# Two contraction tiles per output at the end of three linears, and a last norm in two token halves

### What does this kernel compute?

```python
def first_block(...):
    for l in range(DEPTH):
        ...
        f = (jax.nn.silu(gate) * up) @ w_ffn_out[l]      # a_ffn_out
        x = x + rmsnorm(f, g_post_ffn[l])
        e = p[l] @ w_ple_up[l]                           # a_ple_up
        g = jax.nn.sigmoid(rmsnorm(x, g_ple_gate[l]) @ w_ple_gate[l])   # a_gate
        x = x + rmsnorm(e * g, g_ple_post[l])
...
def second_block(...):
    for l in range(DEPTH):
        ...
        x = x + 0.5 * _swiglu(h, ffn_post_w_gate[l], ffn_post_w_up[l], ffn_post_w_down[l])   # b_post_out
    return _rmsnorm(x, final_norm)                       # final
```

### Which lines change?

In `a_ffn_out` of both layers and in `b_post_out1`, the contraction tiles 20 and 21 are no longer taken one after the other over all outputs: for each output in turn both are taken, and the output is complete. `b_post_out1` does this twice, for tokens 0 to 255 and then 256 to 511; the residual sum, the squares, their sum, the root, the spread, the outputs and the stores of the final norm are made for each half. The second half takes the outputs in another order, so that the two banks that the norm writes come first. Behind `a_ffn_out`, two instead of three of the small products stand ahead of the sum of squares, GpSimd adds the squares ahead of the first gate unit's split, and ScalarE's casts of three gate units move.

```diff
+LAST_ORDER = (tuple(range(8)), (1, 5, 0, 2, 3, 4, 6, 7))
...
-        DIRECT = {"final": 5}
+        DIRECT = {"final": KT - 1}
...
+            for half in range(2):
+                for k in range(0, KT, 2):
+                    sp.wait_ge(y_ready, KT * half + k + 2)
+                    sp.dma_start(y_out[:, k:k + 2, HALF[half]], y[:, k:k + 2, HALF[half]]).then_inc(out_stored, 16)
...
                 gate = f"a_gate{l}"
                 u0 = lin[gate].u0
+                splits(u0)
+                add_squares(f"a_ffn_out{l}", 0, KT - 1)
                 splits(u0 + 1)
-                add_squares(f"a_ffn_out{l}", 0, KT - 1)
                 root(f"a_ffn_out{l}")
...
-            add_squares("final", 0, DIRECT["final"])
-            root("final")
+            for half in range(2):
+                add_squares("final", KT * half, KT * half + KT - 1)
+                root("final", half)
...
-                    if gate and k in (1, 5):
-                        after_unit(lin[f"a_ple_up{name[-1]}"], 0, k // 5)
+                    if gate and k == 5:
+                        after_unit(lin[f"a_ple_up{name[-1]}"], 0, 1)
...
-                ffn_out(f"a_ffn_out{l}", f"a_ffn_in{l}")
+                ffn_out(f"a_ffn_out{l}", f"a_ffn_in{l}", tail=2)
...
+                after_unit(lin[f"a_ffn_out{l}"], 0, FT - 2)
                 after_unit(lin[f"a_ffn_out{l}"], 0, FT - 1)
                 for n in range(4):
                     take_e(l, n)
+                after_unit(lin[f"a_ple_up{l}"], 0, 0)
...
+            for i in range(2 * KT):
+                act.wait_ge(x_ready, XR["b_post1"] + i + 1)
+                square("final", i, x[:, LAST_ORDER[i // KT][i % KT], HALF[i // KT]])
...
             for k in range(KT):
-                update(k)
-            rstd_ready("final")
+                last_sum(0, k)
             for k in range(KT):
...
+                if k == 4:
+                    variance("final", 0)
+                last_sum(1, k)
+            for k in range(KT):
+                if k == 3:
+                    variance("final", 1)
+                output(0, k)
+            for k in range(KT):
+                output(1, k)
...
+                pe.wait_ge(w_lo_ready, L.u0 + FT)
+                pe.wait_ge(mv_lo, L.m0 + FT)
+                if name == "b_post_out1":
+                    last_outputs(L)
+                    return
+                for n in range(8):
+                    for f in (FT - 2, FT - 1):
+                        last = three(banks[BACK[n]], (L.u0 + f) % RING, n, f % 4, False, f == FT - 1)
+                        if n == 7:
+                            last.then_inc(unit_done, 1)
+                    if n < 7:
+                        last.then_inc(out_done, 1)
...
+            def last_outputs(L):
+
+                for half in range(2):
+                    for j in range(KT):
+                        n = LAST_ORDER[half][j]
+                        if half:
+                            pe.wait_ge(x_ready, XR["b_post1"] + n + 1)
+                        for f in (FT - 2, FT - 1):
+                            last = three(banks[BACK[n]], (L.u0 + f) % RING, n, 4 + f % 4, False, f == FT - 1, half, half == 1)
+                        last.then_inc(last_out, 1)
+                        if half and j == 2:
+                            pe.wait_ge(x_ready, XR["b_post1"] + KT + 2)
+                            sum_squares("final", 0)
+                spread("final", 0)
+                sum_squares("final", 1)
+                spread("final", 1)
...
-                for n in range(3):
+                for n in range(2):
                     ple_tile(l, n)
                 sum_squares(f"a_ffn_out{l}")
-                ple_tile(l, 3)
+                for n in range(2, 4):
+                    ple_tile(l, n)
```

More of the change, by code:

```diff
@@ L196, in program @@
         mv_free, mixed_free = sem("mv_free"), sem("mixed_free")
-        out_done = sem("out_done")
+        out_done, last_out = sem("out_done"), sem("last_out")
         bank_free = sem("bank_free")
@@ L452, in program @@
         SPLIT_PRE = ["a_ffn_in0", "a_in1", "a_ffn_in1", "b_pre_in0"]
+        TWO_STEPS = SPLIT_POST + ["final"]
         SQUARES, SQ, USED, STEP, SUMS, n_sq, n_used, n_step, n_sums = {}, {}, {}, {}, {}, 0, 0, 0, 0
@@ L456, in program @@
                 parts = [(k, None) for k in range(SPLIT_FROM)] + [(k, h) for h in (0, 1) for k in range(SPLIT_FROM, KT)]
-            elif n in SPLIT_PRE:
+            elif n in SPLIT_PRE or n == "final":
                 parts = [(k, h) for h in (0, 1) for k in range(KT)]
@@ L462, in program @@
             n_sq += len(parts)
-            n_used += len(parts) - (2 if n in SPLIT_POST else 0)
-            n_step += 2 if n in SPLIT_POST else 1
-            n_sums += 2 if n in SPLIT_POST else n not in DIRECT
+            n_used += len(parts) - (2 if n in TWO_STEPS else 0)
+            n_step += 2 if n in TWO_STEPS else 1
+            n_sums += 2 if n in TWO_STEPS else n not in DIRECT
         def part(half):
@@ L473, in used @@
         def used(name, i):
-            return USED[name] + i - (name in SPLIT_POST and i > KT - 1)
+            return USED[name] + i - (name in TWO_STEPS and i > KT - 1)
         def sq_at(name, i):
@@ L495, in program @@
             XR[n] = n_xr
-            n_xr += 16 if n[0] == "a" and n[2] in "mp" else 8
+            n_xr += 16 if n[0] == "a" and n[2] in "mp" or n == "b_post1" else 8
         XIN = {"a_in1": "a_ple0", "b_pre_in0": "a_ple1", "b_pre_in1": "b_post0"}
@@ L544, in _ @@
                 load(u, u % RING).then_inc(w_loaded[u % RING], 16)
[L545 to L548, removed]
+            for half in range(2):
+                for k in range(0, KT, 2):
+                    sp.wait_ge(y_ready, KT * half + k + 2)
+                    sp.dma_start(y_out[:, k:k + 2, HALF[half]], y[:, k:k + 2, HALF[half]]).then_inc(out_stored, 16)
+            sp.wait_ge(out_stored, 16 * KT)
         @block.gpsimd
@@ L795, in square @@
                     ge(act, sq_used, USED[name] + min(i - 3, RING))
+                elif name == "final":
+                    if i % KT >= RING:
+                        act.wait_ge(sq_used, used(name, i - 3))
                 elif name not in SPLIT_PRE:
@@ L1254, in _ @@
                 ffn_out(f"b_post_out{l}", f"b_post_in{l}", tail=4 if l else 0)
-            for k in range(KT):
-                act.wait_ge(x_ready, XR["b_post1"] + k + 1)
-                square("final", k, x[:, k, :])
+            for i in range(2 * KT):
+                act.wait_ge(x_ready, XR["b_post1"] + i + 1)
+                square("final", i, x[:, LAST_ORDER[i // KT][i % KT], HALF[i // KT]])
         @block.vector
@@ L1965, in _, with last_sum, output @@
                 update = add_down(f"b_post_out{l}")
+            def last_sum(half, j):
+                at, k = HALF[half], LAST_ORDER[half][j]
+                dve.wait_ge(last_out, KT * half + j + 1)
+                nc.vector.scalar_tensor_tensor(out=x[:, k, at], in0=banks[BACK[k]][:, at], scalar=0.5,
+                                               in1=x[:, k, at], op0=ALU.mult, op1=ALU.add).then_inc(x_ready, 1)
+            def output(half, k):
+                at = HALF[half]
+                if k == 0:
+                    spread_ready("final", half)
+                nc.vector.scalar_tensor_tensor(out=y[:, k, at], in0=x[:, k, at], scalar=col("final", k),
+                                               in1=banks[STAT if half else BCAST][:, at], op0=ALU.mult,
+                                               op1=ALU.mult).then_inc(y_ready, 1)
@@ L1966, in _ @@
             for k in range(KT):
-                update(k)
-            rstd_ready("final")
+                last_sum(0, k)
             for k in range(KT):
-                nc.vector.scalar_tensor_tensor(out=y[:, k, :], in0=x[:, k, :], scalar=col("final", k),
-                                               in1=banks[BCAST][:, :], op0=ALU.mult,
-                                               op1=ALU.mult).then_inc(y_ready, 1)
+                if k == 4:
+                    variance("final", 0)
@@ L1975, in _, with three @@
+                last_sum(1, k)
[5 more added lines that the diff above has]
+                output(1, k)
         @block.tensor
         def _(pe):
-            def three(bank, slot, tile, k, first, last, half=None):
+            def three(bank, slot, tile, k, first, last, half=None, again=False):
                 hi, lo = w_hi[:, slot, tile * P:(tile + 1) * P], w_lo[:, slot, tile * P:(tile + 1) * P]
@@ L1980, in three @@
                 at = part(half)
-                nc.tensor.matmul(bank[:, at], hi, mvh[:, k, at], start=first, stop=False)
-                nc.tensor.matmul(bank[:, at], hi, mvl[:, k, at], start=False, stop=False)
-                return nc.tensor.matmul(bank[:, at], lo, mvh[:, k, at], start=False, stop=last)
+                nc.tensor.matmul(bank[:, at], hi, mvh[:, k, at], start=first, stop=False, skip_group_check=again)
```

(19 more changed lines are left out.)

### What does the profiler show before the change?

The page is one execution under the profiler, slowest core; times in us unless marked ns, Lnnn a source line. Parts: engine busy times, 40 slices in busy tenths (PEclk is TensorE's granted clock), DMA queues, the critical chain, the costliest instruction groups (busy, mean ns, idle before and its releaser), DMA issues.

```text
span 3381.1 us, 44218 instructions
## 1 busy us (share of the span) xinstructions
PE 3301.0 (98%) x16096; PEld 2730.6 (81%) x16096; DVE 1182.8 (35%) x1886; ACT 1170.4 (35%) x1848; POOL 1643.8 (49%) x902
## 2 busy tenths in 40 slices
PE   8999999999999999999999999999999999799998
PEld 6788888787788887888888778888888888588887
DVE  4534124445341144511445242124312433421133
ACT  4744222448442233422333432222322233232232
POOL 6725444567254445644456344444544453154443
PEclk9999999999999999999999999999999999899998
DMA  4112222231122222322222112222222222022221
GB/s 150 44 45 99 95 98 98 70 110 38 44 94 96 96 99 69 122 99 93 99 87 88 57 69 97 95 100 93 96 99 95 98 94 81 32 88 99 93 99 56
DMA packets 80800, 293.87 MB, mean 87 GB/s; under 512 B 8971, under 2 KB 9355, under 8 KB 80428
## 3 DMA queue, kind: packets, MB, share of 16 engines
q1 hardware_dynamic: 79344, 286.06, 24.4%
q10 hardware_dynamic: 1340, 6.23, 0.5%
HBM read 290.15 MB, written 2.10 MB: 86 GB/s over the span
## 4 chain that ended last, share of the span: by engine, by line
PE 89%; POOL 4%; DVE 3%; issue 2%; ACT 1%; DMA 0%; POOLq 0%; SPq 0%; DVEq 0%; ACTq 0%
PE bank L1981 28%; PE bank L1983 27%; PE bank L1982 27%; POOL w_lo L558 1%; PE bank L2403 1%; POOL diag L685 1%; PE bank L2364 1%; POOL scr L616 1%; PE bank L2384 1%; PE bank L2027 1%; PE bank L2226 0%; PE bank L2009 0%; DVE y L1610 0%; PE bank L2204 0%; POOL small L610 0%
## 5 line engine op out<-in xcount | busy, mean ns | idle before, releaser
L558 POOL TENSOR_TENSOR w_lo<-w_raw,w_hi 128x1024 fp32r<-128x1024 f32 (+1 forms) x541 | 1307.8, 2421 | 1532.7 <-ACT w_hi L775 1532.5
L1981 PE MATMUL bank<-mvh,w_hi 128*128 128x512 f32 (+1 forms) x4520 | 1741.2, 385 | 34.8 <-DVE mvl L1297 14.7
L1983 PE MATMUL bank<-mvh,w_lo 128*128 128x512 f32 (+1 forms) x4520 | 1718.2, 380 | 0.0
L1982 PE MATMUL bank<-mvl,w_hi 128*128 128x512 f32 (+1 forms) x4520 | 1717.7, 380 | 0.0
L775 ACT ACTIVATE w_hi<-w_raw 128x1024 fp32r<-128x1024 f32 x537 | 568.5, 1060 | 1783.4 <-PE bank L1983 1780.2
L1981 PEld LDWEIGHTS bank<-mvh,w_hi 128*128 128x128 f32 x4520 | 853.4, 189 | 218.8 <-issue 34.3
L1983 PEld LDWEIGHTS bank<-mvh,w_lo 128*128 128x128 f32 x4520 | 853.1, 189 | 161.7
L1982 PEld LDWEIGHTS bank<-mvl,w_hi 128*128 128x128 f32 x4520 | 854.0, 189 | 153.3 <-issue 0.2
L1421 DVE TENSOR_TENSOR scr<-bank,rstd_b 128x512 f32<-128x512 f32 x264 | 181.4, 691 | 994.3 <-PE bank L1983 994.1
L1438 DVE TENSOR_TENSOR mvl<-big,mvh 128x512 fp32r<-128x512 f32 x132 | 269.3, 2051 | 347.4 <-ACT mvh L912 347.4
L685 POOL TENSOR_TENSOR diag<-diag,scr 128x512 f32<-128x512 f32 (+1 forms) x137 | 153.8, 1123 | 24.0 <-ACT scr L800 12.7
(11 more groups left out here) (192 smaller groups left out, 1578.3 us busy)
## 6 DMA issues: line engine op xcount, KB each, us to landing
w_raw<-in_weights SPq DMA_DIRECT2D x537, 512.0 KB, 3.2
x<-in_x SPq DMA_DIRECT2D x8, 256.0 KB, 7.9
out_y<-y SPq DMA_DIRECT2D x4, 512.0 KB, 2.7
tab<-in_dist ACTq DMA_DIRECT2D x2, 640.0 KB
tab<-in_gmlp ACTq DMA_DIRECT2D x2, 640.0 KB
tab<-in_ret_dil ACTq DMA_DIRECT2D x1, 1280.0 KB
y<-in_p ACTq DMA_DIRECT2D x2, 512.0 KB, 4.0
y<-in_rotary ACTq DMA_DIRECT2D x1, 1024.0 KB
```

The lines of the kernel that those rows point to most:

```text
L558: last = nc.gpsimd.tensor_tensor(w_lo[:, slot, at], w_raw[:, slot, at], w_hi[:, slot, at].bitcast(F32), ALU.subtract)
L1981: nc.tensor.matmul(bank[:, at], hi, mvh[:, k, at], start=first, stop=False)
L1982: nc.tensor.matmul(bank[:, at], hi, mvl[:, k, at], start=False, stop=False)
L1983: return nc.tensor.matmul(bank[:, at], lo, mvh[:, k, at], start=False, stop=last)
```

### How long did it take before?

| | before |
|---|---|
| median of 3 runs | 3381.45 us |
| profiled execution, its own time | 3383.26 us |
| its span | 3381.1 us |
| TensorE busy (matmul) | 3301.0 us, 98% |
| GpSimd, VectorE, ScalarE busy | 49%, 35%, 35% |
| mean granted TensorE clock | 0.991 |
| TensorE's share of the chain that ended last | 89% |

### What was predicted before the run?

TensorE, busy for 98% of the span, was taken to bound the kernel. Gains of 10.4 us behind the two a_ffn_out and 6.8 at the end made 17 us: 3364 us, 8 in 10 between 3358 and 3371.

### What happened to the run time?

Run time stayed within half a per cent, down by 0.43%.

The changed kernel takes 3366.14 us (median of 5, 3364.18 to 3369.8) for 3381.45 before: 0.9957 of it, 95% interval 0.9945 to 0.9969, 15.3 us less by the medians. The profiled execution is the longest of the five, 3369.8 us with a span of 3367.9, so its stages add up to 13.2 us (3381.1 - 3367.9), not 15.3.

A forecast was written before the change was run, and what follows sets the result against it.

The forecast's parts named there:

- The two a_ffn_out: Behind both a_ffn_out: pairs make sums ready when TensorE comes; 2.6 us wait and 2.6 clock per layer, 10.4 for two.
- The end: Behind the final linear: the norm, a bare chain, is done in halves; stores end at 3373.5 to 3375, gaining 6 to 7.5 us.
- the first half's norm runs under the second half's matmuls: Final linear: this overlap shortens the end, costing about 0.6 us more of matmuls and 0.7 for sums in between.
- GpSimd's wait for the first root: Final norm: GpSimd waits before adding the second half; additions to about 3364.6, sums, root and spread to 3367.5.
- The strongest way to the other side: Final linear's clock halves, half matmuls cost 11.5 us more; weight splits crowded behind a_ffn_out eat the gain there: 3386.

### Why was the prediction right in size, and wrong about the end?

The main cause of the outcome is that the last two contraction tiles are taken together per output. The outputs then complete 1.36 us apart instead of 0.68, which is near the pace of GpSimd's additions (1.41 us each, 7.05 for five), and GpSimd adds up the norm's squares while TensorE still works on the linear and, behind `a_ffn_out`, on the next one's first two small products. With pairs everywhere and no token halves the kernel took 3367.03 us, against 3366.14 for the whole change and 3381.4 before. With the new order of work behind the two a_ffn_out but no pairs it took 3383.02: nothing gained.

**The two a_ffn_out: right, in mechanism and size.** Taken in pairs, the outputs were to come at the pace of GpSimd's additions, so that TensorE would find the sums ready and its clock would not fall. Forecast were 10.4 us, half of it TensorE's wait for GpSimd's additions (2.6 per layer), half the clock that had fallen. With that part of the change alone the kernel took 10.7 us less (3371.29 for 3381.98); by the traces the feed-forward blocks became 6.3 and 4.9 us shorter. Both waits are gone (2.56 and 2.54 us before), and from the end of the linear to the end of the spread of the norm in layer 0 the granted clock is 1.00 where it was 0.75 (0.55 from the sums on). Without the pairs, but with the new order, the wait was 2.59 us and the clock 0.76: wait and lowered clock come and go together. How much the clock costs differs from trace to trace, and the forecast's 2.6 us per layer came from layer 0 alone: there the old kernel's sums already ran at the lower level (1.87 and 1.85 us), in its layer 1 still at the full one (1.05 and 1.03). In two other kernels with the old a_ffn_out and the same wait it was layer 0 that was shorter, 379.2 and 379.4 us for 380.5 and 381.1 in layer 1. The lower level is visible in layer 1 of the old kernel behind its wait of 2.54 us; matmuls of 512 columns start 0.43 us apart there and 0.227 a little later:

```profile
1317.22 1.05 PE L2009 MATMUL bank<-ones,diag 128*128 128x1 f32 x8 [2.54 <-POOL diag L685]
1318.13 1.03 PE L2014 MATMUL bank<-ones,scr 128*128 128x1 f32 x8
...
1320.12 0.63 PE L1981 MATMUL bank<-mvh,w_hi 128*128 128x512 f32 x1
1320.55 0.63 PE L1982 MATMUL bank<-mvl,w_hi 128*128 128x512 f32 x1
1320.98 0.63 PE L1983 MATMUL bank<-mvh,w_lo 128*128 128x512 f32 x1
...
1323.67 0.39 PE L1981 MATMUL bank<-mvh,w_hi 128*128 128x512 f32 x1
1323.90 0.39 PE L1982 MATMUL bank<-mvl,w_hi 128*128 128x512 f32 x1
```

The Trainium skill (TensorE: Matmul & The Clock Gate, Part 1: The HAM clock gate) says that TensorE's clock has two states, 1.2 and 2.4 GHz, and that idleness leads to the lower one. The trace agrees: 512 columns took 0.43 us at a granted clock of 0.51 (1319.70 to 1322.90, behind the wait) and 0.227 at 1.00.

**The end: near in size, wrong in cause.** The forecast was 6 to 7.5 us, from the step "the first half's norm runs under the second half's matmuls". The changed end alone brought 6.9 us by the medians and 5.6 by the traces. But pairs, with the norm whole and seven squares instead of five added by GpSimd, brought 5.8 by the medians and 5.36 by the traces. The step that failed is that one: the overlap of the halves is worth 0.3 us in this change by the traces (36.28 to 36.00 us from the start of GpSimd's last weight split to the end of the span) and about 1 by the medians (3367.03 to 3366.14, whose runs overlap). The size came out near because the forecast added up the whole chain as it would stand after the change, pairs included; what the pairs alone would bring it did not price. By the traces the gain lies 0.4 us under its range. Two things stand behind this. Taken in pairs, the outputs leave GpSimd time to add seven squares, so TensorE sums eight times directly, in 1.03 us, instead of 24 times, for which it had needed 5.26 us (granted clock 0.50). And the halves pay for what they hide: TensorE's last matmul of the linear is issued 12.4 us after the first of the last two tiles (3341.37 to 3353.80) where whole tokens take 10.7 (47 steps of 0.227), because of 96 half matmuls and of the sums in between; 1.3 of these 1.8 us were forecast.

**GpSimd's wait for the first root: seen, and priced too low.** The forecast had it wait for the first root before it adds the second half, with the additions done 15.7 us after the start of the last two tiles (3364.6 on the old kernel's time, where that start is 3348.94); it was 16.5 (3341.37 to 3357.89). Sums, root and spread were to take 2.9 us, on the full clock; they took 4.2 (3357.89 to 3362.07): TensorE had stood idle for 3.42 us and ran at a lowered clock, four sums in 1.01 us where the first half's had taken 0.58. Over the last 14 us the granted clock was 0.60:

```profile
3354.00:3368.00 14.00, 3.61 (x17) 3.04 (x15) 7.02 (x18) 0.89 (x3) 3.73 (x6) 0.60 0.45 150
```

With three of the second half's squares added ahead of that root the kernel took 3362.65 us, and the end was 2.25 us shorter. So it is this wait that held back what the halves could bring. VectorE's order has a part in it: the first half's sums are done at 3350.38, but VectorE forms their variance only at 3351.58, behind the residual sum of the second half's fourth output, for which it stands idle until 3351.24. So about 1.2 of GpSimd's 2.60 us of idle time come from there; no run moved that step.

**The sum.** 17 us were forecast, 15.3 measured. The two parts measured alone add up to 17.6 us by the medians (10.7 and 6.9), 2.3 more than the whole; by the traces they add up (6.2, 4.9 and 5.6 us), and the stages where nothing was changed took 3.5 us of it back in the one profiled execution. What the 2.3 us in the medians are is not shown. The strongest way to the other side did not come: in the final linear the half matmuls start 0.12 us apart, on the full clock, and TensorE waits for weight splits 5.6 us in the whole program, before and after.

### What carries over to other kernels?

Where a linear accumulates over contraction tiles and a slower engine works on each output, look at the pace at which the last tile completes the outputs: taking the last two tiles together per output cost nothing on TensorE here (its matmuls stayed 0.227 us apart) and halved the rate, so that the slower engine nearly kept up. The idle time that this removes can be worth twice its length, since the clock falls with it (here 5.1 us of waits, 11.1 us gained in the two layers). When a stage is cut into halves, check on the engine that serves both in order that the first half's late step doesn't stand ahead of the second half's early ones, and price pairs and halves apart: here pairs without halves brought 5.4 of the 5.6 us at the end.

### What did the runs show of the hardware that was not expected?

The clock of TensorE fell behind waits as short as 2.54 us in layer 1 of the old kernel and 1.66 us at the end of the kernel in which GpSimd adds before it makes the root, and the loss lay behind the wait: the sums just after it still ran at full pace (1.05 and 1.03 us for eight; 0.61 for four), and the matmuls after them at the lower level (0.43 us apart for 512 columns; 0.92 us for the next four sums, granted clock 0.53). The place and the length of such low stretches differ between kernels whose instructions are the same there: the mixer of the last layer took from 257.2 to 264.1 us in eight traces, at granted clocks from 0.96 down to 0.94. A difference of a few microseconds in one profiled execution is therefore read by stages, not by the span.
